# Layer 2's LayerNorm: sums in four column groups, and mean and deviation spread through DRAM

### What is the reference?

```python
a, ag, z = jnp.split(jnp.einsum('bsd,de->bse', h, w_in_c), 3, axis=-1)
glu = a * jax.nn.sigmoid(ag)
ext, conv_c_new = with_history(glu, hist_c, CCONV_W - 1)      # 30 earlier rows
y = causal_depthwise_conv(ext, w_conv_c) + b_conv_c           # 31 taps
y = jax.nn.silu(layer_norm(y, ln_c_g, ln_c_b))                # over D_INNER = 2048
out = jnp.einsum('bse,ed->bsd', y * jax.nn.silu(z), w_out_c)
```

```python
mu = jnp.mean(xf, axis=-1, keepdims=True)
var = jnp.mean(jnp.square(xf - mu), axis=-1, keepdims=True)
y = (xf - mu) * lax.rsqrt(var + EPS)
```

### Which lines change?

The sums are cut in four pieces, at partitions 0, 32, 64 and 96, so VectorE's and ScalarE's statistics work on 128 partitions and a quarter fewer columns. The two spreading products on TensorE and ScalarE's copies of them are gone. In their place SyncE writes four rows (one of each 32 partitions) to a DRAM tensor, waits for that, and reads them back to all 128 partitions, first for the mean, then for the deviation. VectorE waits for these transfers to land.

```diff
+    stat_d = nc.dram_tensor("stat_rows", [4, 4, 264], F32).ap()
...
 # tensor, phase2(g)
-            W = NC // 3
+            W = NC // 4
...
             def sums(c):
                 h.wait_ge(act.sem, act["sq2", g, c])
                 for src, b in ((ysT[:, c, 0:NC], 6), (tb(SQ, NC), 7)):
-                    for q in range(3):
+                    for q in range(4):
                         ins = h.matmul(PSB[32 * q:32 * q + 32, b, 0:W], lhsT=onesE, rhs=src[:, q * W:(q + 1) * W],
...
-            def bcast(nm, src_o, sig, val):
-                sl = slot((nm, g))
-                h.wait_ge(sig.sem, val)
-                for q in range(3):
-                    ins = h.matmul(PSB[:, 3 * sl + q, 0:W], lhsT=sel[32 * q:32 * q + 32, :], rhs=tf(src_o, W)[32 * q:32 * q + 32, :],
-                                   start=True, stop=True)
-                ins.then_inc(pe.sem, pe.tick(nm, g))
...
             sums(15)
             ztile(3)
-            bcast("mean", FM, dve, dve["mean", g])
             ztile(4)
             fold(qb, 0)
-            bcast("rstd", FV, act, act["root2", g])
             ztile(5)
...
 # scalar, phase2(g)
             z_out(3)
-            bc2("mean", MEAN)
             h.wait_ge(dve.sem, dve["var", g])
-            h.activation(out=tf(FV, W)[0:96, :], in_=tf(FV, W)[0:96, :], func=AF.Sqrt).then_inc(act.sem, act.tick("root2", g))
+            h.activation(out=tf(FV, W), in_=tf(FV, W), func=AF.Sqrt).then_inc(act.sem, act.tick("root2", g))
             warm(AF.Silu, ("z2", g))
             z_out(4)
-            bc2("rstd", RST)
             norm_silu(0)
...
 # vector, phase2(g)
-            m, v = tf(FM, W)[0:96, :], tf(FV, W)[0:96, :]
+            m, v = tf(FM, W), tf(FV, W)
...
             def center(c):
                 if c == 0:
-                    h.wait_ge(act.sem, act["mean", g])
+                    h.wait_ge(landing("mean"), 16 * g + 16)
...
             def normalise(c):
                 t = tf(TT[c % 3], NC)
                 if c == 0:
-                    h.wait_ge(act.sem, act["rstd", g])
+                    h.wait_ge(landing("rstd"), 16 * g + 16)
...
 # sync, phase2(g)
+            def spread_stat(nm, k, src, dst, sig, value):
+                h.wait_ge(sig.sem, value)
+                row = stat_d[k, :, 0:NC // 4]
+                h.dma_start(out=row, in_=tf(src, NC // 4)[0:128:32, :]).then_inc(landing("stat_row"), 16)
+                h.wait_ge(landing("stat_row"), 16 * k + 16)
+                h.dma_start(out=v3(tf(dst, NC), 4), in_=bass.AP(row.tensor, row.offset, [[0, 128], [264, 4], [1, NC // 4]])).then_inc(landing(nm), 16)
...
             for hf in range(2):
                 h.wait_ge(dve.sem, dve["fold", qa, 3, hf])
                 h.dma_start(out=w_dram["wpv"][2 * qa + hf], in_=ring_ap(("fold", 2 * qa + hf))).then_inc(landing("folded%d" % hf), 16)
+            spread_stat("mean", 2 * g, FM, MEAN, dve, dve["mean", g])
+            spread_stat("rstd", 2 * g + 1, FV, RST, act, act["root2", g])
             for hf in range(2):
                 h.wait_ge(act.sem, act["fold", qb, 3, hf])
```

More of the change, by code:

```diff
@@ L1042, in z_out @@
                 ps.out[("z2", g, c)] = ("act", act.n)
[L1044 to L1048, removed]
             def norm_silu(c):
@@ L1483, in fold_out @@
                     ps.out[("fold", q, k)] = ("dve", dve.n)
-            m, v = tf(FM, W)[0:96, :], tf(FV, W)[0:96, :]
+            m, v = tf(FM, W), tf(FV, W)
             def variance():
                 h.wait_ge(pe.sem, pe["sum2", g, 15])
-                h.tensor_copy(out=m, in_=PSB[0:96, 6, 0:W]).then_inc(dve.sem, dve.tick("mean", g))
+                h.tensor_copy(out=m, in_=PSB[:, 6, 0:W]).then_inc(dve.sem, dve.tick("mean", g))
                 h.wait_ge(dve.sem, dve.n)
@@ L1492, in variance @@
                 h.wait_ge(dve.sem, dve.n)
-                h.scalar_tensor_tensor(out=v, in0=PSB[0:96, 7, 0:W], scalar=1.0, in1=v, op0=ALU.mult, op1=ALU.subtract).then_inc(dve.sem, dve.tick("v1", g))
+                h.scalar_tensor_tensor(out=v, in0=PSB[:, 7, 0:W], scalar=1.0, in1=v, op0=ALU.mult, op1=ALU.subtract).then_inc(dve.sem, dve.tick("v1", g))
                 h.wait_ge(dve.sem, dve.n)
```

### What did one profiled run look like?

One profiled execution on the slowest core, in us unless ns is written; L12 is line 12 of the kernel. 1 busy time (PEld: TensorE's weight loads), 2 busy tenths in 40 slices (PEclk: granted clock), 3 DMA queues, 4 the chain that ended last, 5 costly groups with the idle time before them and its releaser, 6 DMA issues.

```text
span 2109.2 us, 38968 instructions; the slowest of 8 cores (2099.7 to 2109.2 us)
## 1 busy us (share of the span) xinstructions
PE 2046.2 (97%) x15749; PEld 1283.8 (61%) x15749; DVE 1041.6 (49%) x1522; ACT 650.6 (31%) x884; POOL 360.1 (17%) x669
## 2 busy tenths in 40 slices
PE   3999999999999999999999999999999999999997
PEld 1645666456666666666666666566665666666664
DVE  3545150552555544555545332656334757747646
ACT  3255302553011112011120233651345622222341
POOL 1012101120011010011100654013552100100100
PEclk9999999999999999999999999999999999999998
DMA  9845758174366665466645898585997643633734
GB/s 206 165 113 81 120 91 137 24 120 72 71 103 102 100 101 101 71 109 103 109 82 91 174 203 176 106 150 118 208 202 155 113 109 70 120 81 71 151 65 163
DMA packets 96240, 248.14 MB, mean 118 GB/s; under 512 B 17192, under 2 KB 44224, under 8 KB 95808
## 3 DMA queue, kind: packets, MB, share of 16 engines
q0 software_dynamic: 57040, 192.48, 51.8%
q1 hardware_dynamic: 38480, 52.52, 9.3%
q10 hardware_dynamic: 544, 0.66, 0.1%
HBM read 349.25 MB, written 13.80 MB: 172 GB/s over the span
## 4 chain that ended last, share of the span: by engine, by line
PE 87%; DMA 5%; DVE 2%; issue 2%; ACT 2%; SPq 1%; POOL 1%; DVEq 0%; ACTq 0%; POOLq 0%
PE ps L400 75%; PE ps L518 3%; PE ps L832 3%; PE ps L670 2%; DMA ring<-w_in_a 2%; DMA ysT<-tmp 1%; DMA ring<-w_ada 1%; PE ps L643 1%; SPq L1886 1%; ACT ysT L1053 1%; PE ps L553 1%; DMA xa_sb<-xa 1%; PE ps L430 0%; PE ps L448 0%; ACT tmp L934 0%
## 5 line engine op out<-in xcount | busy, mean ns | idle before, releaser
L400 PE MATMUL ps<-hT,ring 128*128 128x352 bf16 (+2 forms) x8448 | 1287.7, 313 | 6.1 <-DMA ring<-w_in_a 2.1
L400 PEld LDWEIGHTS ps<-hT,ring 128*128 128x128 bf16 x8448 | 821.1, 98 | 464.3 <-issue 22.8
L400 PE MATMUL ps<-ysT,ring 128*128 128x352 bf16 (+2 forms) x2688 | 408.1, 312 | 1.8 <-DVE xb_sb L1604 0.6
L400 PEld LDWEIGHTS ps<-ysT,ring 128*128 128x128 bf16 x2688 | 260.5, 97 | 147.8 <-issue 5.2
L1793 POOL DMA_DIRECT2D tmp<-tmp x320 | 161.6, 564 | 101.0 <-PE ps L678 60.8
L518 PE MATMUL ps<-ring,hT 128*128 128x512 bf16 x544 | 120.5, 379 | 1.1 <-DMA ring<-w_in_a 1.0
L1443 DVE TENSOR_TENSOR tmp<-tmp,ps 128x1074 bf16<-128x1074 f32 (+3 forms) x64 | 42.5, 707 | 151.5 <-PE ps L400 151.5
L1386 DVE TENSOR_TENSOR tmp<-tmp,ps 128x1074 f32<-128x1074 f32 (+3 forms) x64 | 42.5, 706 | 144.8 <-PE ps L400 144.8
L994 ACT ACTIVATE tmp<-ps 128x1074 f32<-128x1074 f32 (+1 forms) x32 | 33.9, 1059 | 256.1 <-PE ps L400 256.1
L1599 DVE SCALAR_TENSOR_TENSOR xa_sb<-ps,modT,xa_sb 128x1074 f32<-128x1074 f32 (+1 forms) x32 | 42.2, 1320 | 113.5 <-PE ps L400 113.4
L998 ACT ACTIVATE ysT<-ps 128x1074 bf16<-128x1074 f32 (+1 forms) x32 | 33.9, 1059 | 194.8 <-PE ps L400 194.8
(11 more groups left out here) (191 smaller groups left out, 1730.1 us busy)
## 6 DMA issues: line engine op xcount, KB each, us to landing
ring<-w_in_b POOLq DMA_DIRECT2D x64, 512.0 KB, 6.6
ring<-w_ada POOLq DMA_DIRECT2D x48, 512.0 KB, 5.8
ring<-w_in_a POOLq DMA_DIRECT2D x48, 512.0 KB, 13.4
ring<-w_in_c POOLq DMA_DIRECT2D x48, 512.0 KB, 7.3
ring<-w_in_d POOLq DMA_DIRECT2D x24, 512.0 KB, 7.1
tmp<-tmp POOLq DMA_DIRECT2D x160, 69.4 KB, 5.7
tmp<-tmp POOLq DMA_DIRECT2D x160, 66.8 KB, 5.5
ring<-w_out_a POOLq DMA_DIRECT2D x16, 512.0 KB, 9.4
```

The costliest lines, as they stand in the source:

```text
L400: ins = h.matmul(PSB[:, 3 * sl + n, 0:W], lhsT=lw, rhs=rh[:, n * W:(n + 1) * W], start=(first and k == 0), stop=(last and k == len(pairs_) ...
```

### How long did it take before?

| | us |
|---|---|
| time, median of 3 runs | 2110.19 (2109.95 to 2111.14) |
| the profiled execution: its time | 2110.77 |
| its span, slowest core (all cores 2099.7 to 2109.2) | 2109.2 |
| TensorE busy | 2046.2 (97%) |
| VectorE busy | 1041.6 (49%) |
| ScalarE busy | 650.6 (31%) |
| GpSimd busy | 360.1 (17%) |
| mean DMA rate | 118 GB/s |
| sums, second group, c = 15: start of the three for y, of the three for the squares | 1619.06, 1619.22 |
| mean copied to SBUF (L1489), second group | 1619.65, for 0.52 |
| VectorE's copy of the fold product (L1479, L1481), second group | 1630.48, for 1.29 and 0.21 |
| issue of the two stores of folded weights (L1905), first group; second group | 1325.16; 1615.90 |

### Did it help?

The edit cost 0.88% of the run time.

| | before | after |
|---|---|---|
| time, us, median of five | 2110.03 | 2128.66 |
| span of the profiled core, us | 2109.2 | 2126.7 |
| TensorE busy, us | 2046.2 | 2043.8 |
| mean granted TensorE clock, by core | 0.994 to 0.996 | 0.990 to 0.993 |

The kernel is slower: the ratio is 1.0088, with a 95% interval of 1.0075 to 1.01.

The account below looks back on a forecast made before the run. The prediction took TensorE to bound the kernel. Lateness of 3.0 us in the second group and 3.5 in the first, less 2.4 for the sums, made about +4 us: 2114.4 us, range 2102 to 2119.

Parts of the forecast that it names:

- +3.0 and +3.5 us for the mean: TensorE's lateness at the z tile after the next, waiting for a PSUM slot: 3.0 us second group, 3.5 us first.
- -2.4 for the sums: Sums on TensorE: 0.12 us for 0.16 at 264 columns for 352, so 64 sets save about 2.4 us.
- some 5 us behind the mean, about when VectorE is through with the copy: Deviation's arrival after its transfers, when VectorE has copied the fold's product; no cost was added for it.
- The mean's wait: Second group: row lands behind stores at 1627.35, read takes 6.0 us, VectorE's work follows; TensorE 3 us late, not early.
- The first group's half microsecond: First group: the stores land about half a microsecond later after the sums, making 3.5 us.
- The saving: On TensorE: about 2.4 us from cheaper sums; spreading products gone, 3.1 us in the second group, about the same in first.
- the way to a faster time: Small row does not wait for stores, nothing holds TensorE, 6.2 + 2.4 us saved: 2102 us; chance of over 0.2% faster 0.27.

### Why the prediction missed

The prediction was 2114.4 us, range 2102 to 2119; the kernel took 2128.66 (2128.5 by the medians of the table below). Its direction was right and its rise of 4 us is a quarter of what came.

The main cause is that the rows go through DRAM just when the DMA engines are busy. Around the transfers stand, within 20 us, two stores of folded weights, two loads for the next fold and three loads for z tiles, 0.5 MB each, and in the first group the engines were busy 85% of the time from 1326.5 to 1346.0. Without the four transfers the changed kernel took 2107.3 us, with them 2128.5. Kernels that leave out one thing after the other split these 21.2 us:

| kernel | us | step |
|---|---|---|
| before | 2110.0 | |
| products and copies gone, sums in four, no transfers, no waits | 2107.3 | -2.7 |
| with the transfers, which nothing waits for | 2114.5 | +7.2 |
| with the wait for the mean | 2119.6 | +5.2 |
| with the wait for the deviation: the change | 2128.5 | +8.8 |

The forecast's own sum had +3.0 and +3.5 us for the mean, -2.4 for the sums and nothing for the deviation. By the rows the same terms are +0.8, +3.0 and -2.2; what came on top are 9.7 us of waits behind the deviation and 5.8 us of slow z tiles, 17.1 us together, where the spans differ by 17.5.

- **The deviation came "some 5 us behind the mean, about when VectorE is through with the copy".** This is the step of the sum that failed. VectorE was through at 1346.0 and idled until 1353.1; the deviation was used 12.0 us after the mean in the first group and 8.8 in the second. Its row was written while the mean's read ran (6.1 us in the first group), and its own read shared the engines with three weight loads (used 12.0 us after its issue; with those loads held back 6.6). ScalarE's program passes the wait on: it empties z tile 5 only after its first normalised tile, so TensorE stood 5.8 and 3.9 us. That wait, with the slow tiles behind it, costs 8.8 us of the time, and the sum had it at nothing.
- **What the transfers do to others.** The prediction asked when the rows land, and not what their reads, 0.52 MB each, do to the weights that TensorE needs next. With the transfers running unused the loads of the z weights took 12.3 us to land, for 5.8 before and 7.2 without the transfers, and TensorE waited up to 4.9 us for them: 7.2 us of the time. The same traffic laid on the kernel before, with its products kept, cost 8 to 9 us.
- **The mean's wait.** It was forecast from 3.7 to 6.0 us of reading behind stores that land late, so that z tile 6 starts 19.4 us after the last sums; it started 19.4 and 17.3 us after them. The waits of TensorE there were 5.5 and 2.3 us, where the forecast makes some 6 in each group, so this mechanism was there, less than half as large in the second group. The reason given was wrong: the row was thought to stand behind the stores in SyncE's queue. In the second group it landed before a store issued ahead of it, and with the stores on ScalarE's queue the write took 5.7 us all the same and the kernel 2130.4 us. That points to the load of the DMA engines and not to the queue. That the row landed 7.8 and 7.3 us after the last sums, where 8.1 was forecast, was luck.
- **The first group's half microsecond.** The sum made the first group's wait half a microsecond longer, for stores that land that much later after the sums. In the kernel before, the second store takes 11.3 us to land in the first group and 10.3 in the second, so it is 1.0 us.
- **The saving.** The sum counted 2.4 us for the sums (64 times 0.04 is rather 2.6), and the way to a faster time 6.2 more for the products. The rows show both (2.2 for the sums), but without the transfers the time fell by 2.7 us only. Without the transfers TensorE was 4.0 us earlier in the first group (on core 3 the fold after the z tiles starts at 1347.9, before at 1351.9). It lost most of what the second group should have added: on the same core it waited 2.7 us for the convolution's rows where it had waited 0.6, and in the second group 1.7 us for the fold's weights and 0.6 for a z tile's, where it had not waited.
- **The clock.** After three of the four idle stretches TensorE's clock was down, to 0.50 in the first 2 us of the tile behind either stretch of the first group, and these three z tiles took 5.1, 6.5 and 5.4 us for 3.7: 5.8 us in all that no term held.

Still open is how much of the last three steps of the table is the clock and how much the waits themselves; no run held the clock up through an idle stretch.

### What carries over to other kernels?

Before a transfer takes the place of work on an engine, look at the DMA engines in that very stretch and at what they bring to the bottleneck there: a mean of 118 GB/s over the span says nothing of 20 us in which the engines are busy 85% of the time. A small row can be nearly as late as the bulk that is in flight with it (here 5.4 to 6.9 us for 4 KB), and its broadcast of half a megabyte makes that bulk late in turn; here 3.1 us for the products and copies in each group were cheaper than 0.52 MB twice. And price a wait in each engine's program order, the second one as well as the first, with the tiles that TensorE does at half clock behind it.

### What did the hardware show that was not expected?

- A write of 4 KB took 5.4 and 5.7 us up to the next issue with an empty queue of its own, against 1.8 to 2.0 us when the engines were quieter.
- Idle stretches of 3.9 to 5.8 us were each followed by a z tile that took 1.4 to 2.7 us longer; after 2.3 us the tile ran at full clock (3.74 us). With the traffic put on the kernel before, TensorE waited 3.5 us for weights and did the next two tiles at full clock (7.27 us); after 3.7 us in the second group it took 9.96 us for two. The length of the stretch alone does not tell: with the stores on ScalarE's queue a tile took 6.5 us after a wait of 3.3 us, and there the tile ahead of the wait had been slow too (6.2 us).
- The traffic did not delay all cores alike. With it put on the kernel before, one core of each pair (0 and 1, 2 and 3, 4 and 5, 6 and 7) took 2111.8 to 2118.5 us in each of five executions, and the other 2103.1 to 2109.7. What the two of a pair share is not shown here.
